# Joining neighbouring places of a weight ring into one 2 MB transfer

## The chip, the cores and the metric

The kernel runs on the 8 NeuronCores of one Trainium2 chip (two dies, cores 0 to 3 and 4 to 7). All cores work at the same time on their own part of the output and exchange nothing. The metric is the device time of the slowest core in microseconds, lower is better.

## The reference

One layer of a decoder trunk in float32: sequence 256, width 1024, feed-forward width 2816. The mixer is a sparse attention with three branches.

```python
c_act = silu(c)
mod = c_act @ ada_w[0] + ada_b[0]                      # 1024 -> 6 x 1024
sh_m, sc_m, g_m, sh_f, sc_f, g_f = split(mod, 6)
h = rms_norm(x, norm_mix_w) * (1 + sc_m) + sh_m
y = nsa_mixer(h, ...)     # proj = h @ w_in; compressed, selected and window branches; @ w_out
x = x + g_m * y
h = rms_norm(x, norm_ffn_w) * (1 + sc_f) + sh_f
x = x + g_f * ((silu(h @ w_gate) * (h @ w_up)) @ w_down)
```

## The kernel before

The eight cores are four groups of 64 query rows times two halves of the output columns. Each core computes keys and values for all 256 rows, attention for its 64 rows and 16 heads, and the feed-forward layer for its 64 rows and its 512 columns. Weights are used once, so nearly all that a core reads from HBM is one stream of weights, some 70 MB.

**The stream.** `stream_plan` (L69) lists 70 weight tiles in the order of use, `PLAN`. A tile is 128 partitions by `SLOT` = 2048 float32 (1 MB, rows of 8192 bytes), with three exceptions: `gates` (384 columns), the eight tiles of `gate2` and `up2` (1536 columns, rows of 6144 bytes) and the two `down_end` tiles (512 columns). The order is:

- numbers 0 to 13: mix 0, ck 0, v 0, mix 1, mix 2, ck 1, mix 3, mix 4, ck 2, v 1, mix 5, mix 6, ck 3, mix 7
- 14 to 27: ffn_mod 0 and 1, q 0 to 3, cw1 0 and 1, gates, ffn_mod 2 to 6
- 28 to 41: gm 0 to 3, w_out 0 to 3, ffn_mod 7, gate0 0 to 3, up0 0
- 42 to 55: up0 1 to 3, gf 0 and 1, gate1 0 to 3, up1 0 to 3, gate2 0
- 56 to 69: gate2 1 to 3, up2 0 to 3, down 0 to 4, down_end 0 and 1

**The ring.** `ring` has `NSLOT` = 14 places of 1 MB. SP issues all transfers in plan order on one queue (L288 to L298). Tile n goes to place n mod 14, and from number 14 on SP first waits until tile n-14 has been used. Each place has a semaphore `slot_in`, and tile n has landed when that of its place reaches 16 * (n // 14 + 1).

**The users.** VectorE computes the modulation vectors from `mix`, `ffn_mod`, `gm` and `gf` tiles: `modulate` (L520) waits for the tile (L523) and reduces it against the broadcast `c_all` in two instructions (L527). After each `mix` tile it writes the modulated hT chunk of 256 rows (L547). TensorE waits for its tiles in `arrived` (L723, L725). It first projects keys and values from ck and v tiles, chunk by chunk as hT comes (`project`, L753, matmuls of L756), then q, then the compressed keys with cw1 (L830, which also needs the `blocks` of VectorE, L580), then attention, w_out, and the feed-forward rounds gate0, up0, gate1, up1, gate2, up2 (`half_round`, L957; matmuls in `col_tiles`, L732), with a short in_rows step on gf_rep between up0 and gate1 (L907). The last tiles, down 0 to 4 and down_end 0 and 1, are used one by one in the loop at L997 to L1004. Then VectorE multiplies by the gate and adds (L716, L717), and SP stores the result (L300).

The host lays the weights out in `lay_out` (L1008), one DRAM tensor per weight; a tile is a contiguous block of it.

Of the kernel before, what the change touches and what calls it, by code (L numbers as in the profile page):

```python
# [24 lines left out]
P = 128  # L25
# [25 lines left out]
SLOT = 2048  # L51
NSLOT = 14
# [16 lines left out]
def stream_plan():  # L69

    plan = []

    for k in range(KD):
        plan += [("mix", k, 2048)]
        plan += [("ck", k // 2, 2048)] if k % 2 == 0 else []
        plan += [("v", k // 4, 2048)] if k % 4 == 0 else []
    plan += [("ffn_mod", n, 2048) for n in range(2)]
    plan += [("q", n, 2048) for n in range(4)]
    plan += [("cw1", 0, 2048), ("cw1", 1, 2048)]
    plan += [("gates", 0, KD * GATES)]  # L80
    plan += [("ffn_mod", n, 2048) for n in range(2, KD - 1)]
    plan += [("gm", n, 2048) for n in range(4)]
    plan += [("w_out", n, 2048) for n in range(4)]
    plan += [("ffn_mod", KD - 1, 2048)]
    for r, n in enumerate(ROUNDS):
        plan += [(f"gate{r}", j, 4 * n) for j in range(4)]
        plan += [(f"up{r}", j, 4 * n) for j in range(4)]
        plan += [("gf", j, 2048) for j in range(2)] if r == 0 else []
    plan += [("down", n, 2048) for n in range(5)] + [("down_end", n, 512) for n in range(2)]
    return plan  # L90


PLAN = stream_plan()
TILE_AT = {(name, n): at for at, (name, n, _) in enumerate(PLAN)}


MODS = ("mix", "ffn_mod", "gm", "gf")
MOD_AT = {tile: at for at, tile in enumerate(tile for tile in TILE_AT if tile[0] in MODS)}
USED_AT = {tile: at for at, tile in enumerate(tile for tile in TILE_AT if tile[0] not in MODS + ("v",))}

# [9 lines left out]
def trunk_kernel(nc, dram):  # L110
    with ExitStack() as ctx:
        def sem(name):
            return ctx.enter_context(nc.semaphore(name))
# [9 lines left out]
        def at(name, shape, offset):  # L123
            return nc.alloc_sbuf_tensor_at(name, shape, F32, offset=offset)
# [6 lines left out]
        def sb(name, shape):  # L131
            return at(name, shape, region(sized(shape)))

        ring = sb("ring", [P, NSLOT, SLOT])
# [66 lines left out]
        x_nat = at("x_nat", [P, TT, D], r_x)  # L201
# [20 lines left out]
        slot_in = [sem(f"slot_in{i}") for i in range(NSLOT)]  # L222
# [33 lines left out]
        def weights_of(name, n):  # L256

            return ring[:, TILE_AT[name, n] % NSLOT, 0:PLAN[TILE_AT[name, n]][2]]

# [22 lines left out]
        @block.sync  # L282
        def _(sp):
            for t in range(TT):
                sp.dma_start(x_nat[:, t, :], dram["x_nat"][t * P:(t + 1) * P, :]).then_inc(x_in[t], 16)
                if t == 0:
                    sp.dma_start(small[:], dram["small"]).then_inc(small_in, 16)
            for n, (name, j, width) in enumerate(PLAN):  # L288
                if n >= NSLOT:

                    before = PLAN[n - NSLOT][0:2]
                    if before[0] == "v":
                        sp.wait_ge(v_used, before[1] + 1)
                    elif before[0] in MODS:
                        sp.wait_ge(mod_used, MOD_AT[before] + 1)
                    else:
                        sp.wait_ge(used, USED_AT[before] + 1)
                sp.dma_start(ring[:, n % NSLOT, 0:width], dram[name][j]).then_inc(slot_in[n % NSLOT], 16)  # L298
            sp.wait_ge(out_ready, 1)
            sp.dma_start(dram["result"], out_sb[:]).then_inc(out_done, 16)  # L300
            sp.wait_ge(out_done, 16)
# [187 lines left out]
        def _(ve):  # L489
# [30 lines left out]
            def modulate(name, n, out, bias_at):  # L520

                at_n = TILE_AT[name, n]
                ve.wait_ge(slot_in[at_n % NSLOT], 16 * (at_n // NSLOT + 1))  # L523
                w = weights_of(name, n)
                for a in range(2):
                    part = w[:, a * D:(a + 1) * D]
                    ins = v.tensor_tensor_reduce(part, part, c_all[:], 1.0, small[:, bias_at + a:bias_at + a + 1],  # L527
                                                 ALU.mult, ALU.add, out[:, a:a + 1])
                ins.then_inc(mod_used, 1)

                ve.wait_ge(mod_used, MOD_AT[name, n] + 1)
# [188 lines left out]
        def _(pe):  # L720
            t = nc.tensor

            def arrived(name, n):  # L723
                at_n = TILE_AT[name, n]
                pe.wait_ge(slot_in[at_n % NSLOT], 16 * (at_n // NSLOT + 1))  # L725
                return weights_of(name, n)

            def col_tiles(out, lhs, rhs, first, last):
# [279 lines left out]
def lay_out(inputs):  # L1008
# [9 lines left out]
    def columns(vec):  # L1018

        return vec.reshape(-1, P).T  # L1020
# [17 lines left out]
    for half in range(HALVES):  # L1038
        own = [512 * half + 256 * t + np.arange(256) for t in range(2)]
        other = [512 * (1 - half) + 256 * t + np.arange(256) for t in range(2)]  # L1040
        order = np.concatenate([own[0], other[0], own[1], other[1]])
        own = np.concatenate(own)
        w_in_rows = w_in[order]
        m = dict(shared)

        mod_cols = {"mix": (D + order, order), "ffn_mod": (4 * D + order, 3 * D + order)}
        mod_cols = {n: np.stack([w.reshape(KD, P) for w in cols], 1).reshape(-1) for n, cols in mod_cols.items()}
        mod_cols.update(gm=2 * D + order, gf=5 * D + own)
        for name, cols in mod_cols.items():
            m[name] = tiles(ada.T[cols], 2)  # L1050
        m["ck"] = tiles(w_in_rows[:, np.concatenate([kv_cols["c"], kv_cols["k"]])], 2)
        m["v"] = tiles(w_in_rows[:, kv_cols["v"]], 4)
        m["q"] = tiles(w_in_rows[:, q_cols], 2)
        m["gates"] = tiles(w_in_rows[:, gate_cols], KD)
        m["w_out"] = tiles(w_out[out_rows][:, order], 2)
        for name, w in (("gate", a["ffn_w_gate"][0][order]), ("up", a["ffn_w_up"][0][order])):
            for r, n in enumerate(ROUNDS):
                n0 = sum(ROUNDS[:r])
                m[f"{name}{r}"] = tiles(np.concatenate([w[:, FT * t + n0:FT * t + n0 + n] for t in range(2)], 1), 2)
        down = a["ffn_w_down"][0][f_rows][:, own]  # L1060
        m["down"], m["down_end"] = tiles(down[0:20 * P], 4), tiles(down[20 * P:], 1)
        m["x_nat"] = np.ascontiguousarray(a["x"][0][:, order])
        m["table"] = [columns(a["c"][0]), columns(a["norm_mix_w"][0][order]), columns(a["norm_ffn_w"][0][order]),
                      *(columns(ada_b[mod_cols[n]]) for n in ("mix", "ffn_mod", "gm", "gf")), qk, cmp_pos, cmp_w2]
        by_half.append(m)

    cores = []
    for core in range(CORES):
        group, half = divmod(core, HALVES)
        m = dict(by_half[half])  # L1070
# [24 lines left out]
```

## Time and profile before

| | us |
|---|---|
| median of 3 runs | 225.27 |
| lowest, highest run | 224.01, 226.88 |
| profiled execution, span of the slowest core (core 3) | 220.3 |
| spans of the eight cores | 218.2 to 220.3 |

| engine, core 3 | busy us | share |
|---|---|---|
| TensorE matmul | 167.3 | 76% |
| VectorE | 103.2 | 47% |
| ScalarE | 38.7 | 18% |
| GpSimd | 29.3 | 13% |
| DMA queue of SP, share of 16 engines | | 94.9% |

The span runs from the first to the last instruction of the core; the device time of a run also holds what lies around the span. The difference between the median and the span of the profiled execution is 225.27 - 220.3 = 4.97 us. The profile's busy shares are averages over the whole span, so the stages have to be looked at one by one.

### The profile page before, as it was taken

To read this page: it belongs to the slowest core of one execution; us is meant where nothing else is said; L and a number is where in the kernel's file an instruction comes from. 1 tells how busy PE (TensorE), PEld (TensorE's weight loads), DVE (VectorE), ACT (ScalarE), POOL (GpSimd) and SP (SyncE) were. 2 spreads that over 40 slices of the span, in tenths; PEclk is the share of its full clock that TensorE was granted. 3 is DMA by queue.
4 is the path that set the end of the run, shared out by engine and by line. 5 is a ranking of instruction groups with operands and counts; after the bars stand their busy time and mean duration, and the time that the engine had idled before them with its cause. 6 is when DMAs were issued, how large, how long until landed. Compare 5 with 4: busy or idle time off the path is not lost.

```text
span 220.3 us, 2055 instructions; the slowest of 8 cores (218.2 to 220.3 us)
## 1 busy us (share of the span) xinstructions
PE 167.3 (76%) x745; PEld 75.3 (34%) x745; DVE 103.2 (47%) x228; ACT 38.7 (18%) x98; POOL 29.3 (13%) x52
## 2 busy tenths in 40 slices
PE   0679999989999398696766983996487564876564
PEld 0225444434424097343333331331222111323232
DVE  0492947193797956469989944004701010011001
ACT  2311000000070104164876013010002000010000
POOL 7191000049705020000000000000000000000000
PEclk9976999999999859559698899799799999699999
DMA  6999999999999999999999999999999999999930
GB/s 175 285 315 336 354 351 336 330 354 341 345 335 341 322 342 345 320 327 332 330 350 338 333 355 321 348 351 342 341 324 354 341 321 341 316 346 344 328 132 27
DMA packets 10667, 70.33 MB, mean 319 GB/s; under 512 B 1184, under 2 KB 1568, under 8 KB 3104
## 3 DMA queue, kind: packets, MB, share of 16 engines
q1 hardware_dynamic: 10656, 70.19, 94.9%
q8 instruction: 6, 0.10, 0.2%
q14 instruction: 5, 0.04, 0.1%
HBM read 70.05 MB, written 0.13 MB: 319 GB/s over the span
## 4 chain that ended last, share of the span: by engine, by line
DMA 43%; PE 26%; issue 23%; POOL 3%; DVE 2%; SPq 1%; POOLq 0%; ACT 0%; DVEq 0%
DMA ring<-cw 15%; DMA ring<-gate 14%; DMA ring<-down 14%; PE bank L756 10%; PE bank L732 8%; PE bank L830 3%; PE bank L767 1%; SPq L298 1%; PE bank L852 1%; PE bank L750 1%; DVE xn L518 1%; POOL root L342 1%; PE bank L840 0%; PE bank L771 0%; POOL qz L335 0%
## 5 line engine op out<-in xcount | busy, mean ns | idle before, releaser
L527 DVE CUSTOM_DVE_ANT_0 ring<-ring,c_all,small 128x1024 f32<-128x1024 f32 x44 | 55.3, 1293 | 31.4 <-DMA ring<-mix 16.5
L732 PE MATMUL bank<-ring,h2T 128*64 128x512 f32 (+1 forms) x192 | 45.9, 617 | 12.1 <-DMA ring<-gate 6.6
L756 PE MATMUL bank<-ring,hT 128*128 128x512 f32 x96 | 43.9, 609 | 0.0
L732 PEld LDWEIGHTS bank<-ring,h2T 128*64 128x64 f32 x192 | 14.3, 148 | 41.4 <-issue 20.3
L756 PEld LDWEIGHTS bank<-ring,hT 128*128 128x128 f32 x96 | 18.4, 198 | 20.5 <-issue 20.5
L342 POOL TENSOR_TENSOR root<-var,minus_half 128x2 f32<-128x2 f32 (+4 forms) x5 | 6.4, 1277 | 74.5 <-DVE var L688 45.2
L732 PE MATMUL bank<-ring,actT 128*64 128x256 f32 x88 | 10.6, 385 | 4.9 <-DMA ring<-down 4.9
L874 PE MATMUL bank<-kT,qz 128*128 128x512 f32 x16 | 12.8, 920 | 1.0 <-DVE negmax L640 0.9
L705 DVE SCALAR_TENSOR_TENSOR sg<-th,bank 128x512 f32<-128x512 f32 (+1 forms) x3 | 1.9, 641 | 23.0 <-ACT th L480 23.0
L362 POOL TENSOR_SCALAR bias<-dist,small 128x256 f32<-128x256 f32 x8 | 8.6, 1078 | 29.7 <-PE bank L750 29.7
L480 ACT ACTIVATE th<-bank 128x512 f32<-128x512 f32 (+1 forms) x3 | 1.7, 561 | 52.6 <-PE bank L732 52.6
L710 DVE SCALAR_TENSOR_TENSOR act_f<-sg,bank 128x512 f32<-128x512 f32 (+1 forms) x3 | 1.9, 643 | 17.4 <-PE bank L732 17.4
L421 ACT ACTIVATE prob<-prob,negmax 128x256 f32<-128x256 f32 x16 | 8.0, 499 | 10.8 <-DVE negmax L640 10.8
L390 ACT ACTIVATE kcv<-bank 128x1024 f32<-128x1024 f32 x2 | 1.9, 1023 | 43.2 <-PE bank L756 43.2
L739 PE MATMUL bank<-c_diag,ones 128*128 128x512 f32 x4 | 3.5, 1022 | 7.5 <-DVE c_diag L508 7.5
L830 PE MATMUL bank<-ring,blocks 128*64 128x128 f32 x64 | 6.1, 380 | 4.0 <-DMA ring<-cw 4.0
L732 PEld LDWEIGHTS bank<-ring,actT 128*64 128x64 f32 x88 | 5.9, 136 | 9.4 <-DMA ring<-down 7.0
L580 DVE TENSOR_TENSOR blocks<-bank,small 64x512 f32<-64x512 f32 (+1 forms) x8 | 7.9, 982 | 1.3 <-PE bank L806 1.2
L732 PE MATMUL bank<-ring,hT 128*64 128x512 f32 x32 | 7.7, 605 | 0.7 <-DMA ring<-q 0.7
L716 DVE TENSOR_TENSOR mixed<-bank,gf_b 128x256 f32<-128x256 f32 x1 | 0.4, 425 | 16.2 <-PE bank L732 16.2
L885 PE MATMUL bank<-ident,prob 128*128 128x128 f32 x32 | 5.4, 296 | 3.2 <-ACT pt L434 3.1
L640 DVE CUSTOM_DVE_ANT_0 prob<-bank,bias 128x256 f32<-128x256 f32 x16 | 6.2, 422 | 3.5 <-PE bank L874 3.4
(164 smaller groups left out, 158.4 us busy)
## 6 DMA issues: line engine op xcount, KB each, us to landing
ring<-mix SPq DMA_DIRECT2D x8, 1024.0 KB, 25.7
ring<-ffn_mod SPq DMA_DIRECT2D x8, 1024.0 KB, 27.8
ring<-gate SPq DMA_DIRECT2D x8, 1024.0 KB, 30.7
ring<-up SPq DMA_DIRECT2D x8, 1024.0 KB, 26.9
ring<-down SPq DMA_DIRECT2D x5, 1024.0 KB, 30.0
ring<-ck SPq DMA_DIRECT2D x4, 1024.0 KB, 25.7
ring<-q SPq DMA_DIRECT2D x4, 1024.0 KB, 25.0
ring<-gm SPq DMA_DIRECT2D x4, 1024.0 KB, 33.2
```

The source lines that it names most:

```text
L342: g.tensor_tensor(root[0:parts, w], var[0:parts, w], minus_half[0:parts, 0:w.stop - w.start], ALU.pow).then_inc(root_ready, 1)
L362: g.tensor_scalar(bias[:, m, :], dist[:], slope, None, ALU.mult)
L421: s.activation(prob[:, m % 4, br, :], prob[:, m % 4, br, :], ACT.Exp, bias=negmax[:, m, br:br + 1], scale=-1.0, accum_out=den[:, m, br:br ...
L527: ins = v.tensor_tensor_reduce(part, part, c_all[:], 1.0, small[:, bias_at + a:bias_at + a + 1], ALU.mult, ALU.add, out[:, a:a + 1])
L580: last = v.tensor_tensor(dst, src, spread(spread(pos, 1, count), 1, G), ALU.add)
L640: v.tensor_tensor_reduce(prob[:, m % 4, br, :], bank[S_BANK[m % 2]][:, br * SEQ:(br + 1) * SEQ], bias[:, m, :], 1.0, HUGE, ALU.add, ALU.mi ...
L732: ins = t.matmul(out[TQ * ct:TQ * ct + TQ, 0:n], lhs, rhs[:, ct * n:(ct + 1) * n], start=first, stop=last)
L739: t.matmul(bank[half][:, :], ones[:], c_diag[:, 4 * half:4 * half + 4, :].rearrange("p k n -> p (k n)"), start=True, stop=True).then_inc(c ...
L756: last = t.matmul(bank[banks[tt]][:, :], hT[:, k, tt * P:(tt + 1) * P], w, start=(k == 0), stop=(k == KD - 1))
L830: ins = t.matmul(bank[5][TQ * kv:TQ * kv + TQ, 0:P], blocks[:, kv, l, :], w1[kv][:, l * P:(l + 1) * P], start=(l == 0), stop=(l == STRIDE ...
L874: t.matmul(bank[S_BANK[m % 2]][:, :], qz[:, hp, i, :], kT[:, i // 2].rearrange("p b n -> p (b n)"), start=True, stop=True).then_inc(s_read ...
L885: last = t.transpose(bank[PT_BANK[m % 2]][:, to:to + P], prob[:, m % 4, br, kt * P:(kt + 1) * P], ident[:])
```

## The change

Two tiles whose numbers are 2i and 2i+1 lie in neighbouring places of the ring. Where both are full tiles of 2048 columns, and i is over 0, they are now fetched by one transfer of 2 MB: SP waits for both places to be free, then issues at the odd number. Every partition's row is 16384 bytes, contiguous in DRAM and in the ring. The semaphore of the even place counts the joined transfer, for both users. The host puts all weights into one tensor `stream` of 35 blocks of 128 x 4096 float32; tiles that are not joined are read from their half of a block, so that their rows lie 16384 bytes apart. 27 pairs (54 of 70 tiles) are joined. Not joined are mix 0 with ck 0, gates with ffn_mod 2, up1 3 and all of gate2 and up2, down 0, and the two down_end tiles. The joined pairs at the end are down 1 with down 2, and down 3 with down 4.

```diff
 PLAN = stream_plan()
+NPAIR = (len(PLAN) + 1) // 2
+JOINED = [i > 0 and all(width == SLOT for _, _, width in PLAN[2 * i:2 * i + 2]) and 2 * i + 1 < len(PLAN) for i in range(NPAIR)]
+
+def arrivals():
+    count, out = [0] * NSLOT, []
+    for n in range(len(PLAN)):
+        sem_at = n % NSLOT - (n % 2 if JOINED[n // 2] else 0)
+        if not (JOINED[n // 2] and n % 2):
+            count[sem_at] += 1
+        out.append((sem_at, count[sem_at]))
+    return out
+
+ARRIVES = arrivals()
...
-                sp.dma_start(ring[:, n % NSLOT, 0:width], dram[name][j]).then_inc(slot_in[n % NSLOT], 16)
+                if n % 2 and JOINED[n // 2]:
+                    sp.dma_start(ring[:, n % NSLOT - 1:n % NSLOT + 1, :].rearrange("p s n -> p (s n)"), dram["stream"][n // 2]).then_inc(
+                        slot_in[ARRIVES[n][0]], 16)
+                elif not JOINED[n // 2]:
+                    sp.dma_start(ring[:, n % NSLOT, 0:width], dram["stream"][n // 2][:, n % 2 * SLOT:n % 2 * SLOT + width]).then_inc(
+                        slot_in[ARRIVES[n][0]], 16)
...
-                ve.wait_ge(slot_in[at_n % NSLOT], 16 * (at_n // NSLOT + 1))
+                ve.wait_ge(slot_in[ARRIVES[at_n][0]], 16 * ARRIVES[at_n][1])
...
-                pe.wait_ge(slot_in[at_n % NSLOT], 16 * (at_n // NSLOT + 1))
+                pe.wait_ge(slot_in[ARRIVES[at_n][0]], 16 * ARRIVES[at_n][1])
...
+        stream = np.zeros((NPAIR, P, 2 * SLOT), np.float32)
+        for n, (name, j, width) in enumerate(PLAN):
+            stream[n // 2, :, n % 2 * SLOT:n % 2 * SLOT + width] = m[name][j]
+        m = {"stream": stream, **{n: m[n] for n in ("x_nat", "table")}}
```

## Rows read from the trace of the kernel before

**Rows 1.** The page: DMA busy tenths and GB/s by slice, the SP queue
```profile
DMA  6999999999999999999999999999999999999930
GB/s 175 285 315 336 354 351 336 330 354 341 345 335 341 322 342 345 320 327 332 330 350 338 333 355 321 348 351 342 341 324 354 341 321 341 316 346 344 328 132 27
...
q1 hardware_dynamic: 10656, 70.19, 94.9%
```

**Rows 2.** Windows of core 3 and of core 7; last three columns: clock, DMA share, GB/s
```profile
20.00:60.00 40.00, 39.41 (x102) 17.77 (x101) 25.15 (x52) 0.00 (x0) 12.07 (x16) 0.99 1.00 341
80.00:120.00 40.00, 30.42 (x178) 18.52 (x176) 31.34 (x100) 22.69 (x67) 0.54 (x1) 0.80 1.00 335
120.00:174.00 54.00, 41.30 (x192) 15.23 (x190) 19.07 (x36) 5.04 (x12) 0.55 (x1) 0.91 1.00 341
178.00:192.00 14.00, 9.11 (x40) 2.82 (x40) 0.69 (x1) 0.00 (x0) 0.00 (x0) 0.88 1.00 328
...
120.00:174.00 54.00, 48.21 (x212) 19.40 (x214) 25.08 (x52) 9.67 (x25) 0.55 (x1) 0.77 1.00 342
178.00:192.00 14.00, 11.28 (x56) 3.76 (x54) 1.24 (x2) 1.09 (x2) 0.00 (x0) 0.96 1.01 314
```

**Rows 3.** Timeline of SP, core 3: issue start, duration, transfers
```profile
18.69 10.06 SPq L298 DMA_DIRECT2D ring<-ffn_mod  x2
40.72 2.22 SPq L298 DMA_DIRECT2D ring<-q  x4
...
62.98 2.86 SPq L298 DMA_DIRECT2D ring<-ffn_mod  x5
...
125.78 0.96 SPq L298 DMA_DIRECT2D ring<-gf  x2
```

**Rows 4.** Timeline of VectorE, core 3, during the projections: start, duration, idle before
```profile
24.46 1.28 DVE L527 CUSTOM_DVE_ANT_0 ring<-ring,c_all,small 128x1024 f32<-128x1024 f32 x1 [0.17 <-DMA ring<-mix]
...
27.19 0.54 DVE L547 TENSOR_SCALAR hT<-bank,scale,mix_mod 128x256 f32<-128x256 f32 x1
30.72 1.28 DVE L527 CUSTOM_DVE_ANT_0 ring<-ring,c_all,small 128x1024 f32<-128x1024 f32 x1 [2.99 <-DMA ring<-mix]
...
43.28 1.28 DVE L527 CUSTOM_DVE_ANT_0 ring<-ring,c_all,small 128x1024 f32<-128x1024 f32 x1 [5.71 <-DMA ring<-mix]
```

**Rows 5.** Timeline of TensorE, core 3, projections to the compressed keys
```profile
30.01 5.32 PE L756 MATMUL bank<-ring,hT 128*128 128x512 f32 x12
...
35.38 5.32 PE L756 MATMUL bank<-ring,hT 128*128 128x512 f32 x12
...
46.65 0.41 PE L750 MATMUL bank<-ident,xn 128*128 128x128 f32 x2 [0.59 <-DVE hT L547]
...
77.27 6.11 PE L830 MATMUL bank<-ring,blocks 128*64 128x128 f32 x64 [4.00 <-DMA ring<-cw]
```

**Rows 6.** Timeline of VectorE, core 3: blocks, ffn_mod 2, and the two gf tiles
```profile
70.95 5.96 DVE L580 TENSOR_TENSOR blocks<-bank,small 64x512 f32<-64x512 f32 x6
...
81.02 1.28 DVE L527 CUSTOM_DVE_ANT_0 ring<-ring,c_all,small 128x1024 f32<-128x1024 f32 x1 [0.74 <-DMA ring<-ffn_mod]
...
150.92 1.29 DVE L527 CUSTOM_DVE_ANT_0 ring<-ring,c_all,small 128x1024 f32<-128x1024 f32 x1 [13.46 <-DMA ring<-gf]
...
154.01 1.28 DVE L527 CUSTOM_DVE_ANT_0 ring<-ring,c_all,small 128x1024 f32<-128x1024 f32 x1 [0.60 <-DMA ring<-gf]
```

**Rows 7.** Timeline of TensorE, core 3, from up0 to the end
```profile
156.99 0.84 PE L907 MATMUL bank<-ident,gf_rep 128*64 128x128 f32 x8 [4.52 <-DVE gf_rep L701]
157.56 5.22 PE L732 MATMUL bank<-ring,h2T 128*64 128x512 f32 x16
163.66 1.94 PE L732 MATMUL bank<-ring,h2T 128*64 128x512 f32 x8 [0.89 <-DMA ring<-gate]
...
202.33 1.95 PE L732 MATMUL bank<-ring,actT 128*64 128x256 f32 x16 [0.69 <-DMA ring<-down]
205.85 1.95 PE L732 MATMUL bank<-ring,actT 128*64 128x256 f32 x16 [1.57 <-DMA ring<-down]
208.66 1.95 PE L732 MATMUL bank<-ring,actT 128*64 128x256 f32 x16 [0.86 <-DMA ring<-down]
211.84 1.95 PE L732 MATMUL bank<-ring,actT 128*64 128x256 f32 x16 [1.23 <-DMA ring<-down]
214.34 2.81 PE L732 MATMUL bank<-ring,actT 128*64 128x256 f32 x24 [0.55 <-DMA ring<-down]
```

**Rows 8.** DMA view of core 3, 212 to 217 us, in 40 slices
```profile
GB/s 82 16 33 98 16 98 16 33 82 33 82 16 66 0 0 16 33 33 16 33 16 33 16 33 16 16 0 0 0 0 0 0 0 0 0 0 0 0 0 0
```

## The prediction

> **What bounds the kernel now.** I read the page's slices first. The 16 DMA engines are busy in nine tenths or more of nearly every slice, and the rate stands between 315 and 355 GB/s from the third slice to the last but two [rows 1]. The table of windows says the same for long stretches: a DMA share of 1.00 everywhere, at 335 to 341 GB/s with rows of 8192 bytes [rows 2]. The reader is to see that the stream never stops, so TensorE's 76% is not the bound. SP's timeline shows why it never stops: the fill issued at 62.98, ffn_mod 2, is waited for by VectorE until 81.02 [rows 3, 6], 18 us later, so five or six MB lie queued ahead of it. TensorE's timeline then shows who sets the end. In the middle it has work of its own, but from 163.66 on most of its tiles start right behind a landing, and from 202.33 every down tile does [rows 7]. The end is therefore the last landings plus what follows them: 24 matmuls of 2.81 us from 214.34 to 217.15 [rows 7], then VectorE's two small steps and the store.
>
> So three questions decide: does the stream still run without a gap, does it run faster, and what is added behind its last landings.
>
> **Part 1, later landings of the even tiles, projections.** A joined even tile lands with its odd neighbour. The spacing of tiles is 1.0486 MB / 341 GB/s = 3.08 us. In the projections:
>
> - mix 2 comes with ck 1. VectorE started it at 24.46 and ended its hT chunk at 27.73 [rows 4], 3.27 us after the landing. It would start at about 27.5 and end at 30.8, while TensorE began that chunk at 30.01 [rows 5]: 0.8 us late.
> - mix 3 (30.72 before) comes with mix 4 at about 33.8, its chunk is ready at 37.1, TensorE began it at 35.38: 1.7 us late in all.
> - mix 5 (43.28 before) comes with mix 6 at about 46.4, its chunk is ready at 49.6. TensorE was waiting for it until 46.65 even before [rows 5]: 3.0 us late in all.
>
> mix 1 and mix 7 are odd and do not move. So the projections end some 3 us later, and so do the blocks of VectorE, which ended at 76.91 [rows 6]. TensorE started the compressed keys at 77.27, when cw1 and blocks came at nearly the same time [rows 5]. The attention stage therefore starts 2 to 3 us later.
>
> **What hides this.** After up0 TensorE stood idle 4.52 us for gf_rep [rows 7]. That wait moves too: gf 1 comes with gate1 0, so its 154.01 becomes 157.1 [rows 6], and TensorE resumes at 160.1 instead of 156.99. From there TensorE's work up to the last tile is 8 tiles of gate1 and up1 at 1.94 us, 8 of gate2 and up2 at about 1.5 (three quarters of the columns), and down 0 to 4 at 1.95 [rows 7], 37 us, with some 3 us of transposes 40 us. It could end at about 200, and the last landings are at 214. The cover is 14 us, so a delay of 3 us costs nothing at the end. Only if the stream sped up by 14 us would it cost.
>
> **Part 2, fills issued later.** A pair waits for the later of two used tiles, and the uses themselves are 3 us late. The tightest fill is the one at 62.98: it would go out near 66, while the tiles ahead of it land until about 78 (its own landing at 81 less one spacing). 12 us of margin are left. The pair ffn_mod 0 and 1 would go at about 28 instead of 18.69, with the next one at 40.72 [rows 3]; at 28 at most 28 / 3.08 = 9 of the 14 tiles issued can have landed. Later fills were issued 25 us ahead (gf 0 at 125.78, used at 150.92 [rows 3, 6]). The stream does not run dry: cost nothing. SP issues 43 transfers instead of 70 and waits for nobody that matters; nothing but the final store is queued behind its waits.
>
> **Part 3, the end.** down 3 now lands with down 4. Before, TensorE did down 3 at 211.84 and was free again at 213.79, waiting for down 4. Now at 214.34 it has down 3 still to do: 1.95 us [rows 7], in front of the 2.81 us. down 2 with down 1 does no harm: both are done 3.9 us after 208.66, at 212.6, before 214.34. This lies wholly on the path: **+1.95 us**.
>
> **Part 4, the rate of 16384-byte rows.** The trace has no such weight row, so I bound it. 54 tiles, 56.6 MB, take 56.6 / 0.341 = 166 us at today's rate.
>
> - From below: the time per byte stays, 0 us gained. For this speaks that stretches of the same row size already differ, 335 against 341 [rows 2], and that no slice of the page is above 355 [rows 1], as if something beyond the row length held the rate.
> - From above: rows of 6144 bytes run at 328 GB/s on this core, those of 8192 at 341 [rows 2]. Per engine that is 6144 x 16 / 328 = 299.7 ns and 8192 x 16 / 341 = 384.4 ns a row. A straight line through both has 84.7 ns per 2048 bytes and 45.6 ns fixed; a 16384-byte row would take 723 ns, or 362 GB/s, and 166 x (1 - 341/362) = 9.6 us are gained. Core 7 shows 314 against 342 [rows 2], which would give more still.
>
> I take a value near the lower end, 1.5% faster (346 GB/s), since the nearest row is that of 8192 bytes, and half of the gap between 328 and 341 is no larger than the gap between two stretches of equal rows. It gains 166 x 0.015 = **-2.5 us**. The 16 tiles left alone are read from rows 16384 bytes apart; I cost that at nothing (if it ran at 328 instead of 341, their 13.4 MB would take 1.6 us more).
>
> The row says: longer rows, more GB/s, from 328 to 341. The Trainium skill, DMA: Bandwidth & Descriptors, section "iDMA fabric — 4 AXI ports for 8 engines, asymmetric across TPBs", has two cores that share an HBM stack streaming together at about 702 GB/s with rows of 4 KiB, some 351 a core. By that rule rows half as long as these already reach more than this kernel does, and longer rows need bring nothing; the sum would be that of the first rival below, where the fitted line would give that of the second. The traces here bear the rule out in one point only, the ceiling of about 355 in the slices.
>
> **Sum.** 220.3 + 1.95 - 2.5 = 219.8 us of span; with the 4.97 us by which the median stands above the profiled span, 224.8 us.
>
> **The rivals.**
>
> 1. No gain in rate. The transfers are joined, and the engines move bytes at the same pace. Then 220.3 + 1.95 + 4.97 = 227.2 us. The ceiling in the slices speaks for it, the 6144-byte stretch against it. It is also what comes out if the hardware cuts a 16384-byte row into two pieces of 8192 again, so that the change doesn't do what it says.
> 2. The full straight line. A fixed cost per row is real and halves: 220.3 + 1.95 - 9.6 + 4.97 = 217.6 us. For it: the drop in the 6144-byte stretch is there on both cores shown. Against it: 362 is above every slice, and that stretch is also another place in the stream.
> 3. Slower, by straggling engines. At the end the engines do not finish together: from 212 to 215.3 only 16 to 98 GB/s flow, a few engines' worth [rows 8], some 3.3 us of tail while most engines are done. A joined transfer is complete only with its slowest engine and deals its work out in rows twice as long. If the tail doubled with the row, and the rate stayed, the end would be 227.2 + 3.3 = 230.5 us. It decides once the tail grows by more than 2.6 us, (225.27 x 1.02 = 229.8) - 227.2. Against it: each engine gets the same bytes in all, and the last two transfers are small ones as before.
>
> **How the numbers follow.** The likeliest case, a gain of 0.5 to 3% in rate, has 0.40 and its own range is 222.3 to 226.5. The first rival has 0.27, the second, with all that reaches a gain above 4% in rate, 0.18, the third 0.15. The prediction is 224.8. The range from 217.5 to 230 takes in the fitted line at one end and nearly all of the third rival's start at the other, and leaves out less than 2 in 10. About 2% is what a measurement of this kernel can tell from no change, 220.8 to 229.8. Faster by more takes the second rival: 0.18. Slower by more takes the third: 0.15. Within 2%: 0.67.
>
> **What would show it.** The timeline of TensorE should have 40 matmuls of down 3, down 4 and down_end in one run of about 4.8 us before VectorE's last steps; the first down pair should be one run of 32. The windows should show 346 GB/s in 120 to 174, 341 if the first rival holds, over 355 if the second does. The compressed keys (L830) should start at about 80, waiting for blocks and not for cw1, with the DMA share still 1.00. The page should list about 6,800 packets on SP's queue instead of 10,656 if rows stay whole (64 data packets less for each joined tile, and 16 completions less for each pair). The last landing should come near 213; if the DMA view shows a low-rate tail of over 6 us, the third rival is right. A slice with a DMA share well below 9 tenths in the middle would prove Part 2 wrong.

## The result, and the profile after

The changed kernel takes 231.25 us (median, 230.1 to 232.54) against 225.4 us of the kernel before, run beside it. The ratio is 1.0248, with a 95% interval from 1.0207 to 1.0289: slower by 5.6 us. The profiled execution took 230.1 us and has a span of 228.2 us on core 3, 1.9 us less. In every run that was profiled this difference is 1.7 to 2.1 us. So the 4.97 us between median and span of the kernel before are that and some 3 us by which the execution in its profile was faster than the median; it took about 222 us (an estimate, 220.3 plus 1.8). Rates and landings of that first profile have to be read with this in mind.

The windows of core 3 after the change (length, busy times of TensorE, weight loads, VectorE, ScalarE and GpSimd, then granted clock, DMA share, GB/s) answer to [rows 2]; the last four lines are the end of the stream:

```profile
20.00:60.00 40.00, 37.85 (x81) 16.13 (x80) 22.90 (x43) 0.00 (x0) 6.62 (x7) 0.82 1.00 326
80.00:120.00 40.00, 31.99 (x172) 19.62 (x169) 29.21 (x84) 14.33 (x44) 2.18 (x2) 0.65 0.99 330
120.00:174.00 54.00, 44.89 (x204) 18.15 (x204) 28.50 (x61) 12.66 (x34) 0.55 (x1) 0.79 1.00 337
178.00:192.00 14.00, 12.21 (x54) 3.90 (x52) 1.38 (x2) 1.47 (x3) 0.00 (x0) 0.88 0.99 328
...
210.00:215.00 5.00, 0.24 (x4) 0.00 (x0) 0.00 (x0) 0.00 (x0) 0.00 (x0) 0.73 0.90 324
215.00:217.00 2.00, 1.95 (x10) 1.19 (x12) 0.00 (x0) 0.00 (x0) 0.00 (x0) 0.50 0.47 191
217.00:220.00 3.00, 3.00 (x22) 1.75 (x20) 0.00 (x0) 0.00 (x0) 0.00 (x0) 0.65 0.19 69
220.00:225.00 5.00, 5.00 (x48) 2.99 (x44) 0.00 (x0) 0.00 (x0) 0.00 (x0) 1.00 0.01 4
```

The stream still never stops, so Part 2 of the prediction holds, but it is no faster: 326 to 337 GB/s where the first profile had 335 to 341. One stretch that these windows leave out is slower on this core:

```profile
74.00:82.00 8.00, 8.00 (x38) 3.42 (x36) 5.23 (x9) 0.46 (x1) 2.94 (x1) 0.81 0.94 291
```

The kernel before had 329 GB/s there. It is where `gates` lands, and the kernel with only the layout changed is slower there too (see e1 below).

TensorE's timeline after the change (start, duration, operation, and the idle time before it with its releaser), against [rows 5] and [rows 7]:

```profile
86.97 6.67 PE L852 MATMUL bank<-ring,blocks 128*64 128x128 f32 x64 [3.04 <-DVE blocks L602]
...
167.97 0.75 PE L929 MATMUL bank<-ident,gf_rep 128*64 128x128 f32 x8 [1.39 <-DVE gf_rep L723]
...
191.92 1.51 PE L754 MATMUL bank<-ring,h2T 128*64 128x384 f32 x8 [1.79 <-DMA ring<-stream]
...
208.29 1.95 PE L754 MATMUL bank<-ring,actT 128*64 128x256 f32 x16 [0.58 <-DMA ring<-stream]
215.05 9.98 PE L754 MATMUL bank<-ring,actT 128*64 128x256 f32 x72 [4.80 <-DMA ring<-stream]
```

The middle is some 10 us late and costs nothing: at 191.92, as before, TensorE waits for the stream. The end has a new form. TensorE finishes down 0, stands idle for 4.80 us until the first down pair is there, and then runs 72 matmuls without a wait. Not every core shows this: in e17, the same kernel once more, the slowest core waits 1.65 us and then has one run of 32 and one of 40 matmuls, the form that the prediction gave.

### The profile page after: what moved, and what is told of

It reads as the page before. It is cut to its first block, busy times and chain, and to the rows that moved or that the text cites. A ratio compares the mean times of both kernels' runs of the same rounds, so it can differ in the third digit from the quotient of the medians.

```text
span 228.2 us, 2049 instructions; the slowest of 8 cores (223.9 to 228.2 us)
## 1 busy us (share of the span) xinstructions
PE 181.6 (80%) x745; PEld 81.4 (36%) x745; DVE 102.6 (45%) x228; ACT 38.9 (17%) x98; POOL 29.7 (13%) x52
## 3 DMA queue, kind: packets, MB, share of 16 engines
q1 hardware_dynamic: 6768, 70.18, 93.4%
## 4 chain that ended last, share of the span: by engine, by line
PE 37%; DMA 33%; issue 21%; DVE 6%; SPq 1%; ACT 0%; POOLq 0%; POOL 0%; DVEq 0%
DMA ring<-stream 33%; PE bank L778 19%; PE bank L754 11%; DVE blocks L602 3%; PE bank L852 3%; DVE ring L549 1%; PE bank L874 1%; PE bank L772 1%; DVE k_nat L608 1%; PE bank L862 1%; PE bank L976 0%; SPq L319 0%; PE bank L998 0%; SPq L301 0%; PE bank L828 0%
## 5 line engine op out<-in xcount | busy, mean ns | idle before, releaser
L754 PE MATMUL bank<-ring,h2T 128*64 128x512 f32 (+1 forms) x192 | 46.9, 636 | 8.1 <-DMA ring<-stream 7.5
L778 PE MATMUL bank<-ring,hT 128*128 128x512 f32 x96 | 51.2, 691 | 1.2 <-DMA ring<-stream 1.2
L778 PEld LDWEIGHTS bank<-ring,hT 128*128 128x128 f32 x96 | 20.4, 220 | 25.8 <-issue 23.8
L754 PE MATMUL bank<-ring,actT 128*64 128x256 f32 x88 | 11.9, 436 | 5.4 <-DMA ring<-stream 5.4
L896 PE MATMUL bank<-kT,qz 128*128 128x512 f32 x16 | 13.4, 961 | 0.4 <-DVE negmax L662 0.4
L754 PEld LDWEIGHTS bank<-ring,actT 128*64 128x64 f32 x88 | 7.0, 159 | 10.1 <-DMA ring<-stream 6.1
L852 PE MATMUL bank<-ring,blocks 128*64 128x128 f32 x64 | 6.7, 405 | 3.0 <-DVE blocks L602 3.0
L754 PE MATMUL bank<-ring,hT 128*64 128x512 f32 x32 | 9.1, 708 | 0.0
L754 PE MATMUL bank<-ring,oT 128*64 128x512 f32 x32 | 8.8, 702 | 0.0
L907 PE MATMUL bank<-ident,prob 128*128 128x128 f32 x32 | 6.1, 329 | 2.2 <-ACT pt L456 2.2
```

The lines of the kernel that those rows point to most:

```text
L754: ins = t.matmul(out[TQ * ct:TQ * ct + TQ, 0:n], lhs, rhs[:, ct * n:(ct + 1) * n], start=first, stop=last)
L778: last = t.matmul(bank[banks[tt]][:, :], hT[:, k, tt * P:(tt + 1) * P], w, start=(k == 0), stop=(k == KD - 1))
L852: ins = t.matmul(bank[5][TQ * kv:TQ * kv + TQ, 0:P], blocks[:, kv, l, :], w1[kv][:, l * P:(l + 1) * P], start=(l == 0), stop=(l == STRIDE ...
L896: t.matmul(bank[S_BANK[m % 2]][:, :], qz[:, hp, i, :], kT[:, i // 2].rearrange("p b n -> p (b n)"), start=True, stop=True).then_inc(s_read ...
L907: last = t.transpose(bank[PT_BANK[m % 2]][:, to:to + P], prob[:, m % 4, br, kt * P:(kt + 1) * P], ident[:])
```

## The experiments

"The drift" below is the time between the first and the last of the 16 steps by which a transfer's semaphore rises, one step for each DMA engine; "last landing" is the last step of the last weight tile, and "behind it" is the time from there to the end of the span. All three are read from the trace's semaphore records and are means over the eight cores. Where a pair comes as two transfers (e5, e10, e15, e16, e18) both raise one semaphore, and the drift is that of the last 16 of its 32 steps, a rough figure because the two overlap. The first profile of the kernel before has a drift of 4.0, a last landing at 214.4 and 4.8 us behind it. The kernel before takes 225.7 to 226.1 us on two of the chips used (e1 to e8, e12 to e15) and 222.2 on two others (e9 to e11, e16 to e18), so only ratios are compared between chips.

| run | what it is | ratio to before | drift at gf 0, us | last landing, us | behind it, us |
|---|---|---|---|---|---|
| after | changed kernel | 1.0248 (1.0207 to 1.0289) | 8.6 | 219.4 | 6.8 |
| e1 | layout alone | 1.0023 (0.9993 to 1.0053) | 4.1 | 218.8 | 4.7 |
| e2 | joined, tiles apart in DRAM, 8 KB rows | 1.0264 (1.0218 to 1.0311) | 3.8 | 220.8 | 7.0 |
| e3 | only waits for pairs | 1.0074 (1.0045 to 1.0103) | 4.7 | 217.3 | 7.0 |
| e4 | changed, last two pairs single | 1.0123 (1.0042 to 1.0204) | 8.3 | 219.7 | 4.9 |
| e5 | 16 KB rows, halves 0-63, 64-127 | 1.4512 (1.4372 to 1.4652) | 4.7 | 314.1 | 7.7 |
| e6 | before, profiled again | one execution, 225.66 us | 4.5 | 217.6 | 4.7 |
| e7 | stream of before alone | 0.9864 (0.9828 to 0.9900) | 5.1 | 217.2 | 2.5 |
| e8 | stream of after alone | 0.9982 (0.9945 to 1.0019) | 6.2 | 217.7 | 3.0 |
| e9 | joined, written in 8 KB pieces | 1.0275 (1.0223 to 1.0327) | 8.3 | 217.9 | 8.0 |
| e10 | 16 KB rows, even and odd partitions | 1.0208 (1.0157 to 1.0258) | 4.7 | 215.8 | 7.9 |
| e11 | before, 4 KB pieces | 1.0178 (1.0127 to 1.0230) | 5.5 | 218.4 | 5.2 |
| e12 | changed, DRAM rows 20 KB apart | 1.0150 (1.0104 to 1.0196) | 4.0 | 217.9 | 6.4 |
| e13 | e8 again | 0.9999 (0.9966 to 1.0033) | 8.9 | 219.7 | 3.1 |
| e14 | stream alone, rows 20 KB apart | 0.9974 (0.9943 to 1.0005) | 3.3 | 218.3 | 3.0 |
| e15 | stream alone, even and odd | 0.9882 (0.9844 to 0.9919) | 4.6 | 216.4 | 2.5 |
| e16 | e10 with the last two pairs single | 1.0027 (0.9999 to 1.0056) | 4.7 | 214.3 | 5.4 |
| e17 | changed kernel again | 1.0230 (1.0188 to 1.0272) | 7.1 | 215.3 | 7.5 |
| e18 | e10 again | 1.0154 (1.0105 to 1.0203) | 4.9 | 213.5 | 7.8 |

**The parts of the change one at a time (e1 to e4).** The layout alone:

```diff
-JOINED = [i > 0 and all(width == SLOT ...) ...]
+JOINED = [False for i in range(NPAIR)]
```

> All weights in one tensor of 128 x 4096 blocks, as in the changed kernel, but nothing is joined: 70 transfers of 1 MB or less, rows of 8192 bytes that lie 16384 bytes apart. Theory A (where the rows lie in DRAM costs: each engine reads from addresses 16384 bytes apart, and the engines drift apart): most of the 5.8 us stay, 229 to 231 us, and the last landing is near 219 as in the changed kernel. Theory B (joining costs, by later landings of the even tiles) and theory C (the 16384-byte rows or the 2 MB size of a transfer make the engines drift): both say 225 to 226 us, last landing near 215.

0.5 us, with 1 inside the interval and 1.2 us at its upper end. The packet records of the trace (means over the eight cores) show where it can come from. In e1 the 6144-byte rows, now 16384 bytes apart, took 309 ns each, against 295 in e6; with 64 such rows per engine that is 0.9 us, below the 1.6 us bound of Part 4. The 1536-byte rows of `gates` took 153 ns against 80, 0.6 us for 8 rows per engine, which is the slow stretch seen above. With the rows 20480 bytes apart (e12, e14) they took 97 and 87 ns.

Joined, but each tile a block of its own, so that the 256 rows are of 8192 bytes:

```diff
-sp.dma_start(ring[:, n % NSLOT - 1:n % NSLOT + 1, :].rearrange("p s n -> p (s n)"), dram["stream"][n // 2])
+sp.dma_start(ring[:, n % NSLOT - 1:n % NSLOT + 1, :], dram["stream"][n // 2].rearrange("s p n -> p s n"))
```

> Joined transfers of 2 MB with the same waits as the changed kernel, but each tile is a contiguous block again, so that a transfer has 256 rows of 8192 bytes. If the 16384-byte row is what slows the stream: last landing back near 215, 227 us (only the 1.95 us at the end stay). If it is the joining as such (2 MB in one transfer, waits for pairs): 230 to 232 us, as the changed kernel. If it is the placing 16384 bytes apart (A): near 227 us too, told apart from the first by the layout run.

As slow as the changed kernel, with rows of half the length. So the 16384-byte row is not needed for the loss.

The waits of the change on the transfers of before:

```diff
+if JOINED[n // 2] and n % 2 == 0:
+    continue                      # both are issued at the odd number
+for at_n in ((n - 1, n) if JOINED[n // 2] else (n,)): ...
 ve.wait_ge(slot_in[at_n % NSLOT], ...)
+if JOINED[at_n // 2] and at_n % 2 == 0:
+    ve.wait_ge(slot_in[at_n % NSLOT + 1], ...)   # the same for pe
```

> The kernel before with its 1 MB transfers, rows and tensors, but with the waits of the change: SP issues both transfers of a pair when both places are free, and a user of the even tile waits for the odd one too. Theory B: all of the loss is here, 230 to 232 us. Theories A and C: only the end's 1.95 us, about 227 us, with the last landing near 215 and the granted work of the DMA engines as before.

0.74%, 1.7 us, with an interval from 1.0 to 2.3: what Part 3 had for the end, and nothing for the many late even tiles ahead of it. The last landing is that of e6, 217.3 against 217.6, and the time behind it is 7.0 us against 4.7. Some 4 us of the loss are elsewhere.

The changed kernel with down 1 to 4 as four transfers (`0 < i < 31` in JOINED):

> The changed kernel, but down 1 to down 4 come as four transfers of 1 MB. The step of the prediction that put 1.95 us on the end expects 231.2 - 2 = 229.3 us. If the end is set by TensorE's backlog of two pairs (72 matmuls in one run in the changed kernel), it gains more, 3 to 4 us, 227.5 us. If the end is bound by the last landing alone with nothing of its own behind it: 231 us.

1.25% less than the changed kernel, 2.8 us. Taken together the two intervals leave about 2 us to either side, so this does not tell 1.95 from 3 to 4. The landings do. With single tiles the last matmul ends 2.85 us behind the landing of down 4 on every core of the first profile, e1 and e6, the 24 matmuls of [rows 7]. In the changed kernel it is 4.9 us (mean over the cores, 4.6 to 5.6), in e3 5.0, and in e4 3.0. So the last pair puts 2.1 us behind the landings where 1.95 were priced. The rest of the 2.8 us is inside the interval.

What goes on top of 1.95 on some cores is TensorE's clock. These are windows of e3 on its slowest core, one ahead of its last run of matmuls, which starts at 213.29, and two in it (columns as above):

```profile
210.00:213.00 3.00, 0.00 (x0) 0.00 (x0) 0.00 (x0) 0.00 (x0) 0.00 (x0) 0.96 0.99 351
213.00:215.00 2.00, 1.71 (x8) 1.12 (x10) 0.00 (x0) 0.00 (x0) 0.00 (x0) 0.50 0.64 228
215.00:217.00 2.00, 2.00 (x16) 1.37 (x14) 0.00 (x0) 0.00 (x0) 0.00 (x0) 0.71 0.25 101
```

and this is TensorE's timeline of e4:

```profile
213.07 4.58 PE L754 MATMUL bank<-ring,actT 128*64 128x256 f32 x32 [0.74 <-DMA ring<-stream]
217.95 1.95 PE L754 MATMUL bank<-ring,actT 128*64 128x256 f32 x16 [0.30 <-DMA ring<-stream]
220.42 2.81 PE L754 MATMUL bank<-ring,actT 128*64 128x256 f32 x24 [0.52 <-DMA ring<-stream]
```

A pair lands every 5 to 7 us at the end, so TensorE waits nearly 5 us at a stretch on these cores instead of 1 to 1.6 us twice. Behind that wait the granted clock is 0.50, its 1.2 GHz level, in 215 to 217 us of the changed kernel and in 213 to 215 of e3, and 72 matmuls take 9.98 us in the changed kernel where 24 in 2.81 us [rows 7] would make them 8.4. Most of these 1.5 us fall into time that TensorE would have spent waiting: the two pairs land 4.9 us apart on core 3 (215.0 and 219.9), and the first pair's 32 matmuls at full clock take 3.9. What reaches the end there is 0.35 us, the matmuls ending 5.1 us behind the second landing against 4.76 (1.95 and 2.81). With single tiles e4 waits 0.3 to 0.7 us and its clock, 0.81 in 210 to 215 us, is 1.00 for the last run, 220 to 225 us. The Trainium skill, TensorE: Matmul & The Clock Gate, Part 1: The HAM clock gate, says that an idle array is throttled and activity releases it. The traces agree: 0.50 behind the wait of 4.8 us, and 1.00 behind one of 1.64 us in e6 (below).

**Before once more, and the stream alone (e6 to e8, e13).**

> The kernel before, profiled once more on the chip of these runs, so that windows and landings are compared on one chip: 225.5 us, DMA rate in 20 to 60 us somewhere between the 341 GB/s of its first profile and the 334 of the kernel in which only the layout changed. If the rate here is 334 too, the lower rates of all later profiles are the chip's and not the change's.

Its down tiles in TensorE's timeline:

```profile
206.46 1.95 PE L732 MATMUL bank<-ring,actT 128*64 128x256 f32 x16 [0.38 <-DMA ring<-down]
209.42 1.95 PE L732 MATMUL bank<-ring,actT 128*64 128x256 f32 x16 [1.01 <-DMA ring<-down]
213.00 1.95 PE L732 MATMUL bank<-ring,actT 128*64 128x256 f32 x16 [1.64 <-DMA ring<-down]
215.47 1.95 PE L732 MATMUL bank<-ring,actT 128*64 128x256 f32 x16 [0.52 <-DMA ring<-down]
217.95 2.81 PE L732 MATMUL bank<-ring,actT 128*64 128x256 f32 x24 [0.53 <-DMA ring<-down]
```

and the window around two of its waits:

```profile
210.00:215.00 5.00, 3.31 (x30) 1.68 (x26) 0.00 (x0) 0.00 (x0) 0.00 (x0) 1.00 0.91 318
```

Its rates in 20 to 60 and 120 to 174 us are 329 and 336 GB/s, so the lower rates after the change mean nothing by themselves. e17, on a chip where the kernel before takes 222.2 us, has 342 GB/s in 120 to 174 us (mean over the cores), as the first profile has. Against the rows of e6 the changed kernel has down 2 at 215.05 instead of 213.00, 2 us late, and ends its matmuls at 225.03 instead of 220.76, 4.3 us late. The 2.3 us between the two are the time behind the landings again; the 2 us compare two executions and are only a hint.

For the stream alone, every engine but SP is emptied (VectorE only clears the result), and SP waits for landings in place of uses:

```diff
-before = PLAN[n - NSLOT][0:2]        # wait for its use
+sp.wait_ge(slot_in[(n - NSLOT) % NSLOT], 16 * ((n - NSLOT) // NSLOT + 1))
```

> Only the stream: SP loads the 70 tiles of the kernel before as 1 MB transfers into the ring, each waiting for the landing of the tile 14 places ahead; nothing is computed and the stored result is zeros. 70 MB at 340 GB/s are 206 us, about 212 us as a run. This is the base for the next one.

> Only the stream, with the joined 2 MB transfers of 16384-byte rows; nothing is computed and the stored result is zeros. If the loss of about 4 us that is not explained by waits lies in the DMA itself (drift of the engines, rate): 4 us more than the stream of the kernel before. If it comes from the interplay with the users (places that come free later, issues that wait): the same time within 1 us. If longer rows do help the rate, as the prediction had it: 2 to 3 us less.

> Only the stream of the changed kernel, nothing computed and zeros stored, once more with more rounds and beside the next two: ratio to the kernel before 0.998 as the first time, 1.2% above the stream of the kernel before at 0.986.

The stream by itself takes 98.6% of the kernel before, so the kernel is nearly nothing but its stream. Joined it takes 1.2 to 1.35% more, about 3 us, with no user at all, so that part of the loss lies in the transfers. (0.6 us of it stand behind the last landing, 3.0 to 3.1 us in e8, e13 and e14 against 2.5 in e7 and e15; no run says why.) The rate in the middle does not show it: 338 GB/s in 120 to 174 us for e7, 337 for e13. The end does. These are the GB/s of 12 us at the end, 40 slices, first the stream of before (208 to 220 us, core 6):

```profile
GB/s 273 328 382 328 164 328 410 273 328 246 335 348 307 287 355 314 287 335 191 137 89 55 55 48 27 27 27 27 27 27 20 20 27 27 14 0 0 0 0 27
```

and that of after (e13, 208 to 222 us, core 4):

```profile
GB/s 269 380 316 293 293 281 339 117 345 181 217 205 211 146 298 53 135 70 70 123 6 94 0 64 76 23 70 0 47 47 0 47 0 18 23 23 29 0 0 0
```

In the first the full rate holds until 213.4 (18 slices of 0.3 us) and the last engine is done at 218.5. In the second it falls from about 211 (slices of 0.35 us), and the last engine is done at 220.9: 10 us of tail instead of 5. The engines finish less together, as the drift in the table says, 8.9 us against 5.1. They do not work more: all packet times of a core, divided by its 16 engines, sum to 211.4 us in e7, and to 211.5 in e8 and 212.3 in e13 (means over the cores).

**Row length or transfer (e5, e9 to e11, e15).** Each pair as two transfers of 1 MB with whole 16384-byte rows:

```diff
+for half in range(2):
+    rows = slice(64 * half, 64 * half + 64)      # e5;  slice(half, P, 2) in e10, e15, e16, e18
+    sp.dma_start(ring[rows, ...], dram["stream"][n // 2][rows]).then_inc(...)
...
-            count[sem_at] += 1
+            count[sem_at] += 2 if JOINED[n // 2] else 1
```

> The changed kernel with the same pairs, waits and 16384-byte rows, but each pair comes as two transfers of 1 MB, one for partitions 0 to 63 and one for 64 to 127; users of the pair wait for both. If the 2 MB size of one transfer is what slows the stream: 227.5 us as in the kernel that only waits for pairs (ratio 1.007). If the length of the row is what lets the engines drift apart: 231 us (ratio 1.025), with the first and the last engine's landings again 7 to 8 us apart in the middle.

> The same pairs, waits and 16384-byte rows, but each pair comes as two transfers of 1 MB, one for the even and one for the odd partitions, so that each transfer still writes all over the partitions (with partitions 0 to 63 alone the stream ran at 217 GB/s). If the 2 MB size costs: 228 us. If the 16384-byte row costs: 231 us with the drift of 7 us. If half of the partitions slows a transfer however they are chosen: 300 us or more.

> Only the stream, nothing computed and zeros stored: 16384-byte rows, each pair as two transfers of 1 MB for even and for odd partitions. If one transfer of 2 MB over all partitions is the cause: 0.986 with a small gap between engines. If the 16384-byte row is: 0.998.

e5 told nothing on the question and much on another: see the end. The even and odd rows did. The drift is that of the kernel before; up1 3, one transfer of 1 MB in every run, says the same without the overlap, 5.4 us in e15 against 5.7 in e7 and 9.0 in e13. In the stream alone the time is too, 0.988 against 0.9999 beside it and 0.986 of e7, and the packet times sum to 211.5 us an engine. Rows of 16384 bytes took 772 ns each, 8192-byte rows in e7 391: per byte 1.4% less. The tiles left alone use that up, among them the 6144-byte rows, 309 ns in e15 against 292 in e7. Long rows are harmless, and in sum they gain nothing.

In the kernel the even and odd rows gave less: 1.0208 (e10) against 1.0275 of e9 beside it, 0.7% where the stream has 1.2%, and 228 us of a 225.5 us kernel, 1.011, had been expected if the size costs. The intervals of e9 and e10 overlap a little; e17 and e18 below repeat the step.

The other way round, a joined transfer whose rows are written as two pieces of 8192 bytes:

```diff
-ring = sb("ring", [P, NSLOT, SLOT])
+ring = sb("ring", [P, NSLOT, SLOT + 8])
...
-sp.dma_start(ring[:, n % NSLOT - 1:n % NSLOT + 1, :].rearrange("p s n -> p (s n)"), dram["stream"][n // 2])
+sp.dma_start(ring[:, n % NSLOT - 1:n % NSLOT + 1, 0:SLOT], dram["stream"][n // 2].rearrange("p (s n) -> p s n", s=2))
```

> The changed kernel with its 27 joined transfers and its tensor, where a partition's 16384 bytes are contiguous in DRAM, but the ring's places lie 8224 bytes apart, so that each row is written as two pieces of 8192 bytes. Theory: the 16384-byte piece lets the engines drift. Then the gap between the first and the last engine's landing falls from 7 us back to 4 in the middle, and the time to 228 us (ratio 1.01: waits of the pairs and the layout). Rival: the 2 MB size of one transfer costs, whatever its pieces; then 231 us (1.025).

The page counts 10224 packets, so the pieces are of 8192 bytes, and drift and time are those of the changed kernel. Together with e15 this clears the length of the row. What the slow forms share (after, e2, e9, e13) is one transfer of 2 MB over all partitions. Splitting it by even and odd partitions changes its size and the partitions of each transfer at once; no run parts these two.

The kernel before with its rows in pieces of 4096 bytes (18208 packets on the page):

> The kernel before with its 1 MB transfers, but each row of a full tile is two pieces of 4096 bytes, from two halves of the tile in DRAM. If time falls with shorter pieces as it rose with longer ones: 1 to 2 us less, 224 us, and less drift. If the fixed cost per piece that the prediction fitted (45 ns) is real: 64 more pieces a tile, 4 more per engine and MB x 2, 68 x 8 x 45 ns = 24 us more. If only what is beyond the engines counts: the same time.

Shorter pieces cost 4 us (1.0178, from 1.0127 to 1.0230), neither the gain of the first theory nor the 21 us or so that 45.6 ns for each of 8 more pieces, 59 tiles, would make. The fitted line of Part 4 is refuted; from its own side too, as it had 723 ns for a row of 16384 bytes, and those of the changed kernel took 777 (mean over the cores).

**Addresses (e12, e14).** `stream` with rows of 5120 float32, of which 4096 are read:

```diff
-stream = np.zeros((NPAIR, P, 2 * SLOT), np.float32)
+stream = np.zeros((NPAIR, P, 2 * SLOT + 1024), np.float32)
...
-    dram["stream"][n // 2]
+    dram["stream"][n // 2][:, 0:2 * SLOT]
```

> The changed kernel, joined 2 MB transfers of 16384-byte rows, but the rows lie 20480 bytes apart in DRAM instead of 16384. Theory: all engines and cores read at the same offsets of 2 MB blocks, and that makes some engines slow; then the gap from the first to the last engine's landing falls from 7 or 8 us to 4, and the time by 3 us to a ratio of 1.01. Rival: it is the shape of one transfer (all 128 partitions, 16 KB each), wherever the rows lie; then the ratio stays at 1.025 with the gap of 7 to 8 us.

> Only the stream, nothing computed and zeros stored, joined transfers with the DRAM rows 20480 bytes apart. If the addresses are the cause: 0.986, as the stream of the kernel before. If the transfer's shape is: 0.998.

The drift is gone in both, so the addresses take part in it. The time is 0.8 to 1% lower in the kernel, but in the stream alone only 0.25%, inside the intervals. Core 5's windows of e14 show the other side:

```profile
120.00:174.00 54.00, 0.00 (x0) 0.00 (x0) 1.00 1.00 328
```

328 GB/s instead of 337, and 331 against 337 as means over the cores: the engines keep together at a lower rate, and their packet times sum to 213.3 us, 1.9 more than in e7. e2 is the same, a drift of 3.8 us, but 327 GB/s in 20 to 60 (mean over the cores) where e1 on the same chip has 332. In the stream alone each form of the 2 MB transfer paid, once in drift and once in rate. In the kernel it is less clear: e12 has 332 and 335 GB/s in 20 to 60 and 120 to 174 (means over the cores), about the 332 and 336 of e6. The Trainium skill, DMA: Bandwidth & Descriptors, section "Latency and other measured facts", tells of copies slowed by row pitches from 512 KiB up, which a few KiB of padding repaired. No run here has such a pitch; at 16 KiB the padding took the drift away and most of the extra time of the short `gates` rows, not the cost of the stream.

**Both causes away (e16 to e18).**

> Rows of 16384 bytes as two transfers of 1 MB for even and odd partitions, and down 1 to 4 as single tiles. If the loss of the change is the sum of two things, the shape of a 2 MB transfer (1.2% of the stream) and what waits behind the last pairs (1.2%, e4), both are gone here: ratio 1.000 to 1.006 (the layout's 0.2% stays). If the remaining waits for pairs cost too: 1.01.

> The changed kernel once more, beside the other two on the same chip: ratio 1.025 as before.

> Even and odd partitions with all 27 pairs, on the same chip as the changed kernel: by the stream runs it should be 1.2% below it, 1.013; by the first run of it, 0.4% to 0.7% below it, 1.02. TensorE's wait of nearly 5 us ahead of the last two pairs, with its clock at half speed behind it, stays.

On one chip: 1.0230 as changed, 1.0154 with even and odd transfers (0.8% less, the last landing 1.8 us earlier), 1.0027 with single tiles at the end too (1.3% less again, as e4; 2.4 us less behind the last landing). What is left is the layout's 0.2%, with 1 at the edge of the interval. The two causes are the loss, and each is clear of noise: the first by two pairs of runs that agree (e9 and e10, e17 and e18) and by the stream alone, the second by the time behind the landings. The slowest core of e18 shows the end with pairs:

```profile
209.76 11.00 PE L756 MATMUL bank<-ring,actT 128*64 128x256 f32 x72 [3.10 <-DMA ring<-stream]
```

and e16 with the same transfers and single tiles:

```profile
209.15 2.33 PE L756 MATMUL bank<-ring,actT 128*64 128x256 f32 x16 [0.51 <-DMA ring<-stream]
211.81 5.86 PE L756 MATMUL bank<-ring,actT 128*64 128x256 f32 x40 [0.32 <-DMA ring<-stream]
```

On this chip the granted clock at the end is 0.81, a down tile takes 2.33 us and the last 24 matmuls 3.4, so all that stands behind the landings is dearer: 5.4 us with single tiles, 7.5 to 7.8 with pairs. The slowest core of e17 pays 7.4 us behind its last landing, against the 7.7 of this core of e18, with a wait of only 1.65 us and a clock of 0.81 from 211 us to the end:

```profile
211.55 4.43 PE L754 MATMUL bank<-ring,actT 128*64 128x256 f32 x32 [1.65 <-DMA ring<-stream]
216.40 5.48 PE L754 MATMUL bank<-ring,actT 128*64 128x256 f32 x40 [0.43 <-DMA ring<-stream]
```

The long wait is therefore not needed for the loss; the second tile of the pair is.

No version beats the kernel before.

## Why the prediction was wrong, step by step

The prediction was 224.8 us with a range to 230; the time is 231.25. The step that failed is Part 4, the gain in rate.

**Part 1 held, with a wrong size.** The compressed keys wait for the blocks, as forecast, but start at 86.97 and not at 80. Most of that is TensorE's clock in this execution, 0.82 in 20 to 60 against 0.99 [rows 2]: twelve projection matmuls take 6.48 us where they took 5.32 [rows 5], eight times over. The cover took all of it, and e3 shows the late even tiles at no cost. VectorE's start of mix 3 shows the late landing itself:

```profile
35.83 1.28 DVE L549 CUSTOM_DVE_ANT_0 ring<-ring,c_all,small 128x1024 f32<-128x1024 f32 x1 [3.01 <-DMA ring<-stream]
```

It was at 30.72 [rows 4], with 33.8 forecast.

**Part 2 held, with less margin than forecast.** The DMA share is 0.99 to 1.00 but for 0.94 where `gates` lands, and the page shows no idle slice. The tightest fill, ffn_mod 2, went out at 73 us and not near 66. By the semaphore steps the fastest engine still had about 3 us or more of earlier transfers to do at every fill, on every core.

```profile
GB/s 144 279 329 333 307 330 327 325 333 339 322 325 333 307 300 346 327 348 330 306 345 340 348 333 327 350 327 336 339 345 327 303 358 320 309 335 337 291 42 23
...
q1 hardware_dynamic: 6768, 70.18, 93.4%
```

**Part 3 held, in mechanism and size.** 1.95 us were priced. The time behind the last landing grew by 2.1 us (after against the first profile and e6) and 2.2 us (e3 against e6), and by 2.4 us at a clock of 0.81 (e18 against e16), where the tile itself takes 2.33. The ratios, 1.7 us in e3, 2.8 in e4 and again in e16 against e18, agree with that within their intervals. The forecast form, runs of 32 and of 40, is there in e17; in the profile of the changed kernel the 4.80 us wait brings the clock to 0.50 and both pairs become one run of 72, which adds 0.35 us on that core.

**Part 4 failed, and with its sign.** "I take a value near the lower end, 1.5% faster", -2.5 us. The rows stayed whole, 6768 packets where about 6,800 were forecast, and the stream got slower by 1.2%, some 2.7 us (e13 against e15, and e8 against e7). The gap between 6144- and 8192-byte rows had been read as a fixed cost per row; e11 and e15 show there is none of that size to gain. The bounds were drawn from 0 to -9.6 us only, with nothing on the other side, though no row excluded a loss. The tiles left alone, costed at nothing, have 0.5 us in e1 (1.0023, with 1 inside the interval); their bound was drawn for 13.4 MB, and they are 12.3. Measured one by one the terms are 2.1 us for the end, 1.7 (e18 against e17) to 2.7 for the transfers and 0.5 for the layout, 4.3 to 5.3 of the 5.6 us.

**The third rival came nearest**, 230.5 us: a longer tail of straggling engines. It is what the end shows, but its reason was wrong, so its closeness is in part luck. It laid the straggling to rows twice as long, and e9 has it with short rows, e15 long rows without it. Its sign, a low-rate tail of over 6 us, is there in the stream alone (10 us in e13). It got 0.15, because "each engine gets the same bytes in all" seemed to exclude it. The work of an average engine did stay nearly the same, 211.4 us in e7 against 211.5 and 212.3 in e8 and e13. What grew is the spread between the engines, and the kernel waits for the last of them.

Left open is why the engines drift in a 2 MB transfer over all partitions, and why of the forms that don't drift e2 and e14 run at a lower rate.

## What to carry to other kernels

Where a deep queue already keeps the DMA engines busy, as here with a share of 1.00, a larger transfer had no start-up cost left to save, and it paid twice: its engines finished less together (1.2% of the stream), and what waited for it worked in larger lumps (2.1 us behind the last landing). Price the last transfers by what has to run behind them, at the clock that TensorE has there: that part of the prediction, 1.95 us, came out at 2.1, and at 2.4 where the clock is 0.81 and the tile takes 2.33 us. Measure from the last landing and not only by ratios, since it parts the two costs where the intervals do not. When the trace shows no operation of the new size, give the unknown price a bound on the losing side too.

## What the runs showed of the hardware that was not expected

- Transfers for 64 neighbouring partitions ran at 64% of the rate of those for all 128 or for every second partition. In e5 core 3 shows

```profile
20.00:60.00 40.00, 28.69 (x61) 11.93 (x61) 13.11 (x25) 0.00 (x0) 0.00 (x0) 0.87 1.01 217
```

217 GB/s at a DMA share of 1.01, so the engines were busy and slow: a row of 16384 bytes took 1211 ns, against 772 in e15 (means over the cores). With even and odd partitions the stream ran at 340 (e15, 120 to 174 us, core 0). Why is open; no run tried another choice of 64.
- Short rows suffered from a distance of 16384 bytes in DRAM: 1536-byte rows took 153 ns (e1) against 80 in a contiguous block (e6), and 87 when the distance was 20480 (e14).
- The stream alone is only 1.4% faster than the kernel that computes beside it.
- The same kernel before had its last landing at 214.4 us (mean over the cores) in one profile and 217.6 in another. Landings of two executions can't tell 2 us. The time behind the last landing can, 4.8 and 4.7 us in these two.
